# Down projection of a hybrid encoder layer: eleven pairs of contraction blocks in four groups instead of three

## The chip, the cores and the metric

The kernel computes one encoder layer in float32 on one core of a Trainium2 chip. The metric is the device time of one execution in microseconds (us). The engines in the text: PE is TensorE (matmuls), DVE is VectorE, ACT is ScalarE, POOL is GpSimd, and SP is SyncE, which here only waits and issues DMAs.

## The reference, cut to what matters

The layer norms its input, projects it, mixes it (windowed attention and a state-space scan), and ends in a feed-forward part with a short convolution. The change touches only the last matrix product and what follows it:

```python
D_MODEL = 1024; SEQ = 2048; D_FF = 2816
def rmsnorm(x, g):
    xf = x.astype(jnp.float32)
    xf = xf * lax.rsqrt(jnp.mean(xf * xf, axis=-1, keepdims=True) + EPS)
    return (xf * g.astype(jnp.float32)).astype(x.dtype)
...
    h2 = rmsnorm(x, norm_ffn_pre)
    gate = h2 @ w_ffn_gate
    up = h2 @ w_ffn_up
...
    f = jax.nn.gelu(gate) * up
    return x + rmsnorm(f @ w_ffn_down, norm_ffn_post)
```

`f` is 2048 x 2816 and `w_ffn_down` 2816 x 1024.

## The kernel before

**The product as seven products.** The gate, up and down projections are done as 2 x 2 block products with seven multiplications instead of eight (`OPS = 7`). In the down projection the two halves of the contraction are the rows 0 to 1407 and 1408 to 2815 of `w_ffn_down`, each 11 blocks of 128. Block k of the one half and block k of the other are one *pair*; there are `PAIRS` = 11. The two halves of the outputs are columns 0 to 511 and 512 to 1023, and the two halves of the tokens are two row tiles of 128.

**Units.** The work of the tail goes in *units* `u`. The 44 units before the down projection (`UNITS`) are those of gate and up. A down unit is 256 tokens (two row tiles) by all 1024 outputs by the pairs of one *group*. A group is a run of pairs (`DOWN_PAIRS`, 3, 4 and 4 of them), and each group goes over all eight token blocks (`DOWN_PER = 8`): group 0 is the units v = 0 to 7 (v is u less `UNITS`), group 1 v = 8 to 15, group 2 v = 16 to 23.

**A unit on PE.** Each of the seven products of a unit is, for every pair of the group, three matmuls of 128 x 512 columns (`added_products`, L527 to L529: high by high, high by low, low by high, since each float32 operand is split in two float32r parts). So a unit of s pairs is 21 s matmuls.

**What feeds a unit.** The stationary side `a` comes from `f`: SP loads two halves (`load_half`), POOL forms four sums of them (`sum_one`, `sum_three`, `sum_two`, `sum_four`, L1317 to L1337), ACT takes the high part (`split_a`, L1648), DVE the low part (`split_a`, L1898). There is one buffer for each of the seven `a`, so `split_a(u + 1, j)` follows product j of unit u. All of this has a width of 128 times the pairs of the group: 384 or 512 elements.

**What a unit leaves.** DVE and POOL add the banks into `y` (`dn_y`, four blocks of 512). DVE does `add_six` (L2086), `add_seven` (L2093), `add_c11` (L2098), `down_c12` (L2109), `down_c21` (L2118); POOL adds `u_two` into one block in group 0 and into three blocks in the later groups (L1369), and then `p_five` (L1372). None of these depends on the number of pairs. In all groups but the last, SP stores `y` to the DRAM scratch `down_sums` (`store_sums`, L1221); in all groups but the first it loads it again ahead of the unit (`load_sums`, L1229). `add_seven` waits for that load, and product 6 waits for `add_seven` (`y_dd`).

**The last group** also does the norm and the residual of the unit before: ACT squares (`square_row`, L1727), POOL takes the root in three small steps for each row tile (`row_root`, L1377 to L1381), and DVE scales and adds the residual (`finish_row`, L2126 and L2130, each 128 x 1024), twice a unit.

**A turn.** Between two groups the moving side `b` (the weights of the group's pairs, 7 x s pieces of 128 x 512) is made new: ACT's `split_b` (L1661), DVE's `split_b` (L1904) and `difference_two` (L1948), POOL's `down_t_one`, `down_t_three`, `down_t_four` (L1349, L1355, L1361). There is one buffer for each piece, so this falls in the last unit of the old group and the first of the new one, written out by hand in `turn_down` (from group to group) and `turn_to_down` (from gate and up to group 0). The order on every engine is fixed by the code; engines meet only in semaphores.

Of the kernel before, what the change touches and what calls it, by code (L numbers as in the profile page):

```python
# [514 lines left out]
PER_PASS = 2 * PAIRS  # L515
UNITS = 2 * PER_PASS
OPS = 7
DOWN_PAIRS = (3, 4, 4)
DOWN_FIRST = (0, 3, 7)
DOWN_PER = TOK // (2 * P)  # L520
DOWN_UNITS = len(DOWN_PAIRS) * DOWN_PER
ALL_UNITS = UNITS + DOWN_UNITS


# [428 lines left out]
def stage_tail(nc, attn_scratch, y_scratch, gate_scratch, w_glu, b_glu, w_attn, w_ssm, merged_scratch, w_out, gain, x, x_mid, ffn_gain, feat_late, w_gate, w_up, conv_w, conv_b, f_scratch,  # L953
# [3 lines left out]
    with ExitStack() as ctx:  # L957
# [80 lines left out]
        b_lo_ready = m.sem("gu_b_lo_ready")  # L1038
# [31 lines left out]
        d_scaled_ready = m.sem("dn_scaled_ready")  # L1070
# [103 lines left out]
        def _(sync):  # L1174
# [5 lines left out]
            def load_half(n):  # L1180
# [9 lines left out]
                if u >= UNITS:  # L1190
                    g, pair = down(u)
                    sync.wait_ge(f_stored, (PAIRS + (7 if g == 0 else PAIRS)) * 16)
                    ks = slice(DOWN_FIRST[g], DOWN_FIRST[g] + DOWN_PAIRS[g])
                    sync.dma_start(raw[:, n % 3, 0:DOWN_PAIRS[g]].rearrange("p k e c -> p k (e c)"),
                                   f_halves[h][:, ks, pair * 2 * P:(pair + 1) * 2 * P]).then_inc(raw_in[n % 3], 16)
# [12 lines left out]
            def load_down_weights(g, k):  # L1208

                sync.wait_ge(b_lo_ready, pairs_before(g + 2) * OPS)  # L1210
                for h in range(2):
                    sync.dma_start(feat_raw[:, h * KHALF + k], down_halves[h][:, DOWN_FIRST[g] + k])\
                        .then_inc(w_in, 16)
# [8 lines left out]

            def load_sums(u):
                v = u - UNITS
                if v < 2 * DOWN_PER + 2:
                    sync.wait_ge(y_stored, (v - 1) * 16)
                else:
                    sync.wait_ge(d_scaled_ready, 2 * (v - 1 - 2 * DOWN_PER))
                sync.dma_start(y_of(u).rearrange("p e n c -> p (e n c)"), down_sums[down(u)[1]])\  # L1229
                    .then_inc(y_in[v % 2], 16)  # L1230

# [40 lines left out]

            for n in range(2 * UNITS, 2 * ALL_UNITS + 6):
                u = n // 2
                now = u - 2 - UNITS
                if n < 2 * ALL_UNITS:
                    load_half(n)
                if n == 2 * UNITS + 1:
                    store(2 * PAIRS - 2)
                elif n == 2 * UNITS + 4:  # L1280
                    store(2 * PAIRS - 1)
                if n % 2 == 0 and 1 <= now <= 2 * DOWN_PER:
                    store_sums(UNITS + now - 1)
                    if now + 1 >= DOWN_PER:
                        load_sums(UNITS + now + 1)
                if n % 2 and 0 <= now < 2 * DOWN_PER and now % DOWN_PER in range(1, 5) \
                        and now % DOWN_PER - 1 < DOWN_PAIRS[now // DOWN_PER + 1]:
                    load_down_weights(now // DOWN_PER + 1, now % DOWN_PER - 1)
                if n % 2 and now > 2 * DOWN_PER:
                    if now + 1 < DOWN_UNITS:  # L1290
                        load_sums(UNITS + now + 1)
                    store_rows(UNITS + now - 1)
                    if now + 1 < DOWN_UNITS:
                        load_rows(UNITS + now + 1)
                if n % 2 and now == 2 * DOWN_PER:
                    sync.wait_ge(b_lo_ready, pairs_before(5) * OPS)
                    sync.wait_ge(pn.stored, TILES * 16)
                    sync.dma_start(d_gain.rearrange("p a b -> p (a b)"), row_broadcast(ffn_post_gain))\
                        .then_inc(d_gain_in, 16)
                    for e in range(2):  # L1300
                        load_rows(UNITS + now + e)
# [176 lines left out]
        def _(pe):  # L1478
# [112 lines left out]

            for u in range(UNITS, ALL_UNITS):
                for j in SECOND if turns(u) else range(OPS):
# [3 lines left out]
        def _(act):  # L1597
# [117 lines left out]
            def square_row(u, e):  # L1715
                v, t = u - UNITS, 2 * down(u)[1] + e
                if e == 0:
                    act.wait_ge(y_c11, v + 1)
                    act.wait_ge(y_c12, v + 1)
                else:  # L1720
                    act.wait_ge(y_c21, v + 1)
                    act.wait_ge(y_p_five, v + 1)
                if t >= 2:
                    act.wait_ge(d_sum_ready, t - 1)
                else:
                    act.wait_ge(b_lo_ready, pairs_before(5) * OPS)
                act.activation(d_scaled[:, e].rearrange("p a b -> p (a b)"), y_of(u)[:, e].rearrange("p a b -> p (a b)"),  # L1727
                               ACT.Square, accum_out=d_stat[:, e, 0:1]).then_inc(d_square_sum, 1)

# [1853 lines left out]
```

## Time and profile before

| | us |
|---|---|
| median of 3 timed runs | 2686.94 (2684.64 to 2687.8) |
| the profiled execution's own time | 2680.28 |
| its span, first to last instruction | 2678.5 |
| PE busy | 2561.4 (96%) |
| DVE busy | 1774.1 (66%) |
| ACT busy | 976.9 (36%) |
| POOL busy | 1141.5 (43%) |

The busy shares are means over the whole program. The down projection is its last sixth: its first matmul starts at 2204.20 us, the last unit's matmuls end at 2666.9 us. Where the boundary of a unit is given in the text, it is found by counting matmuls of L527 to L529 (63 for a unit of three pairs, 84 for one of four).

### The profile page before, as it was taken

How to read it: one execution, taken by the hardware profiler on the slowest of the kernel's cores; microseconds unless marked ns; L12 is line 12 of the kernel's file. 1: busy time of each engine (PE TensorE's matmuls, PEld its weight loads, DVE VectorE, ACT ScalarE, POOL GpSimd, SP SyncE). 2: the span in 40 equal slices, each digit the busy share in tenths (PEclk: the TensorE clock that was granted, in tenths of full speed). 3: DMA queues.
4: the chain of work that ended last, by engine and by line, in shares of the span. 5: the costliest groups of instructions: out<-in, count | busy, mean ns of one | idle time of the engine just before them, and what ended most of it. 6: DMA issues, size and time to landing. Idle time of an engine off the chain costs nothing. (4 is left out here: it accounts for less than half of the span.)

```text
span 2678.5 us, 33897 instructions
## 1 busy us (share of the span) xinstructions
PE 2561.4 (96%) x11854; PEld 2070.6 (77%) x11854; DVE 1774.1 (66%) x2292; ACT 976.9 (36%) x1770; POOL 1141.5 (43%) x1236
## 2 busy tenths in 40 slices
PE   7999899899999799999989999999999998999898
PEld 6887566688887588878878888877888886778776
DVE  5212786677897175554687766787776776675898
ACT  5221776512211250123353333343333343432432
POOL 2073000388783000012244354425434445677798
PEclk9999999999999899999999999999999999999999
DMA  6484878644527746465434222223222214455365
GB/s 216 131 291 115 163 159 224 204 136 145 164 94 216 171 147 215 176 161 164 145 100 153 74 89 87 87 70 119 76 82 92 83 57 163 145 201 197 142 198 187
DMA packets 321489, 390.93 MB, mean 146 GB/s; under 512 B 52272, under 2 KB 255024, under 8 KB 313008
## 3 DMA queue, kind: packets, MB, share of 16 engines
q1 hardware_dynamic: 266272, 304.35, 37.4%
q10 hardware_dynamic: 49088, 50.91, 5.8%
q0 software_dynamic: 5968, 33.56, 3.7%
q8 instruction: 96, 1.57, 0.3%
q14 instruction: 65, 0.53, 0.1%
HBM read 255.07 MB, written 133.69 MB: 145 GB/s over the span
## 5 line engine op out<-in xcount | busy, mean ns | idle before, releaser
L527 PE MATMUL tl_banks<-gu_b_hi,gu_a_hi 128*128 128x512 f32 x1848 | 728.5, 394 | 44.2 <-DVE gu_b_lo L1904 25.6
L528 PE MATMUL tl_banks<-gu_b_hi,gu_a_lo 128*128 128x512 f32 x1848 | 724.4, 392 | 0.0
L529 PE MATMUL tl_banks<-gu_b_lo,gu_a_hi 128*128 128x512 f32 x1848 | 723.9, 392 | 0.0
L527 PEld LDWEIGHTS tl_banks<-gu_b_hi,gu_a_hi 128*128 128x128 f32 x1848 | 350.0, 189 | 132.4 <-issue 29.9
L1898 DVE TENSOR_TENSOR gu_a_lo<-gu_raw,gu_a_hi 128x512 fp32r<-128x512 f32 (+1 forms) x340 | 317.5, 934 | 141.4 <-ACT gu_a_hi L1648 141.4
L529 PEld LDWEIGHTS tl_banks<-gu_b_lo,gu_a_hi 128*128 128x128 f32 x1848 | 350.0, 189 | 73.9
L528 PEld LDWEIGHTS tl_banks<-gu_b_hi,gu_a_lo 128*128 128x128 f32 x1848 | 350.2, 190 | 71.1
L1648 ACT ACTIVATE gu_a_hi<-gu_raw 128x512 fp32r<-128x512 f32 (+1 forms) x340 | 208.6, 616 | 340.2 <-PE tl_banks L529 306.4
L1317 POOL TENSOR_TENSOR gu_s_one<-gu_raw 128x512 f32<-128x512 f32 (+1 forms) x68 | 95.9, 1411 | 227.1 <-DVE gu_a_lo L1898 196.2
L1330 POOL TENSOR_TENSOR gu_raw<-gu_s_one,gu_raw 128x512 f32<-128x512 f32 (+1 forms) x68 | 97.4, 1433 | 152.1 <-DVE gu_a_lo L1898 151.6
L3492 POOL TENSOR_TENSOR bases<-gs_states,bases 128x512 f32<-128x512 f32 (+2 forms) x90 | 111.7, 1241 | 65.5 <-POOLq L3513 42.3
L1337 POOL TENSOR_TENSOR gu_s_one<-gu_raw 128x512 f32<-128x512 f32 (+1 forms) x68 | 98.4, 1447 | 95.2 <-DVE gu_a_lo L1898 94.1
L146 PE MATMUL pi_banks<-pi_feat_hi,pi_w_hi 128*128 128x512 f32 (+1 forms) x344 | 131.3, 382 | 6.1 <-DVE pi_feat_lo L331 6.1
L1898 DVE TENSOR_TENSOR gu_a_lo<-gu_s_one,gu_a_hi 128x512 fp32r<-128x512 f32 (+1 forms) x136 | 109.8, 807 | 39.9 <-ACT gu_a_hi L1648 39.2
L1388 POOL TENSOR_TENSOR gu_conv<-gu_conv,gu_gate 128x512 f32<-128x512 f32 (+1 forms) x66 | 97.1, 1473 | 86.7 <-DVE gu_gate L1975 36.2
L2022 DVE SCALAR_TENSOR_TENSOR gu_conv<-gu_gate,gu_taps,gu_conv 128x1023 f32<-128x1023 f32 (+1 forms) x88 | 131.4, 1493 | 3.1
L1648 ACT ACTIVATE gu_a_hi<-gu_s_one 128x512 fp32r<-128x512 f32 (+1 forms) x136 | 83.7, 616 | 127.0 <-PE tl_banks L529 90.5
L148 PE MATMUL pi_banks<-pi_feat_lo,pi_w_hi 128*128 128x512 f32 (+1 forms) x344 | 130.1, 378 | 0.0
L147 PE MATMUL pi_banks<-pi_feat_hi,pi_w_lo 128*128 128x512 f32 (+1 forms) x344 | 129.9, 378 | 0.0
L1904 DVE TENSOR_TENSOR gu_b_lo<-feat_raw,gu_b_hi 128x512 fp32r<-128x512 f32 x133 | 112.3, 895 | 8.1 <-ACT gu_b_hi L1661 8.1
L3492 DVE TENSOR_TENSOR bases<-gs_states,bases 128x512 f32<-128x512 f32 (+2 forms) x90 | 116.2, 1291 | 2.3
L794 POOL DMA_DIRECT2D br_rows<-gates x16 | 8.6, 539 | 249.3 <-DMA merged<-br_rows 125.5
(299 smaller groups left out, 5170.2 us busy)
## 6 DMA issues: line engine op xcount, KB each, us to landing
gu_raw<-in_w_ffn_gate SPq DMA_DIRECT2D x44, 512.0 KB, 3.8
gu_raw<-in_w_ffn_up SPq DMA_DIRECT2D x44, 512.0 KB, 3.8
gs_w_raw<-in_w_in SPq DMA_DIRECT2D x40, 512.0 KB, 4.7
gates<-gs_gate_out ACTq DMA_DIRECT2D x64, 256.0 KB, 2.8
br_rows<-gates POOLq DMA_DIRECT2D x16, 1024.0 KB, 7.1
down_sums<-dn_y SPq DMA_DIRECT2D x16, 1024.0 KB, 5.8
gu_raw<-f SPq DMA_DIRECT2D x32, 512.0 KB, 3.8
dn_y<-down_sums SPq DMA_DIRECT2D x16, 1024.0 KB, 5.0
```

The costliest lines, as they stand in the source:

```text
L146: pe.matmul(out, w_hi, x_hi, start=first, stop=False)
L147: pe.matmul(out, w_lo, x_hi, start=False, stop=False)
L148: return pe.matmul(out, w_hi, x_lo, start=False, stop=last)
L527: pe.matmul(out, w_hi, x_hi, start=first, stop=False, skip_group_check=again)
L528: pe.matmul(out, w_lo, x_hi, start=False, stop=False, skip_group_check=again)
L529: return pe.matmul(out, w_hi, x_lo, start=False, stop=last, skip_group_check=again)
L1337: pool.tensor_tensor(s_one[:, ks], raw_half(u, 1)[:, ks, 0], raw_half(u, 0)[:, ks, 0], ALU.subtract)\
L1648: act.activation(a_hi[:, j, 0:pairs_of(u)], a_source(u, j), ACT.Copy).then_inc(a_hi_ready, 1)
L1898: dve.tensor_tensor(a_lo[:, j, ks], a_source(u, j), a_hi[:, j, ks].bitcast(F32), ALU.subtract)\
L1904: dve.tensor_tensor(b_lo[:, j, k], b_source(p, j, k), b_hi[:, j, k].bitcast(F32), ALU.subtract)\
L2022: dve.scalar_tensor_tensor(out=out, in0=gate[:, e, j:j + size], scalar=weight[j], in1=out, op0=ALU.mult, op1=ALU.add).then_inc(tap, 1)
L3492: engine.tensor_tensor((by_re, by_im)[n], source, factor, ALU.mult).then_inc(done, 1)
```

## The change

The eleven pairs are cut as 2, 3, 3, 3. The group count goes from three to four and the down units from 24 to 32; the places that meant "the last group" by `2 * DOWN_PER` now use `DOWN_LAST`. No other line changes. The line numbers of the changed kernel are one higher from L519 on.

```diff
-DOWN_PAIRS = (3, 4, 4)
-DOWN_FIRST = (0, 3, 7)
+DOWN_PAIRS = (2, 3, 3, 3)
+DOWN_FIRST = (0, 2, 5, 8)
 DOWN_PER = TOK // (2 * P)
 DOWN_UNITS = len(DOWN_PAIRS) * DOWN_PER
+DOWN_LAST = DOWN_UNITS - DOWN_PER
...
-                if v < 2 * DOWN_PER + 2:
+                if v < DOWN_LAST + 2:
                     sync.wait_ge(y_stored, (v - 1) * 16)
                 else:
-                    sync.wait_ge(d_scaled_ready, 2 * (v - 1 - 2 * DOWN_PER))
+                    sync.wait_ge(d_scaled_ready, 2 * (v - 1 - DOWN_LAST))
...
-                if n % 2 == 0 and 1 <= now <= 2 * DOWN_PER:
+                if n % 2 == 0 and 1 <= now <= DOWN_LAST:
                     store_sums(UNITS + now - 1)
...
-                if n % 2 and 0 <= now < 2 * DOWN_PER and now % DOWN_PER in range(1, 5) \
+                if n % 2 and 0 <= now < DOWN_LAST and now % DOWN_PER in range(1, 5) \
                         and now % DOWN_PER - 1 < DOWN_PAIRS[now // DOWN_PER + 1]:
                     load_down_weights(now // DOWN_PER + 1, now % DOWN_PER - 1)
-                if n % 2 and now > 2 * DOWN_PER:
+                if n % 2 and now > DOWN_LAST:
...
-                if n % 2 and now == 2 * DOWN_PER:
-                    sync.wait_ge(b_lo_ready, pairs_before(5) * OPS)
+                if n % 2 and now == DOWN_LAST:
+                    sync.wait_ge(b_lo_ready, pairs_before(2 + len(DOWN_PAIRS)) * OPS)
...
-                    act.wait_ge(b_lo_ready, pairs_before(5) * OPS)
+                    act.wait_ge(b_lo_ready, pairs_before(2 + len(DOWN_PAIRS)) * OPS)
```

In numbers of instructions: the matmuls stay 88 x 21 = 1848 (8 units by 11 pairs), and so do the pieces of `b` (77). The `a` splits and sums become one third more and narrower; the additions into `y`, the stores of `down_sums` (16 to 24) and its loads (16 to 24) grow by eight units; there is one more turn.

What DVE does in one unit of the last group, before. `gu_a_lo` is the low part of `a`, `dn_y` the two buffers of `y`, `tl_banks` PSUM, `dn_scaled` and `dn_rows` the norm and the residual rows.

```order
L2126 SCALAR_TENSOR_TENSOR dn_scaled<-dn_y_9874,dn_stat,dn_gain_rows 128x1024
L2130 TENSOR_TENSOR dn_rows<-dn_rows,dn_scaled 128x1024
L2093 TENSOR_TENSOR dn_y_9873<-dn_y_9873,tl_banks 128x512
L1898 TENSOR_TENSOR gu_a_lo<-gu_raw,gu_a_hi 128x512
L2086 TENSOR_TENSOR gu_u_two<-gu_u_two,tl_banks 128x512
...
L2098 TENSOR_TENSOR dn_y_9873<-dn_y_9873,tl_banks 128x512
L1898 TENSOR_TENSOR gu_a_lo<-gu_raw,gu_a_hi 128x512
L2109 TENSOR_TENSOR dn_y_9873<-dn_y_9873,tl_banks 128x512
L1898 TENSOR_TENSOR gu_a_lo<-gu_s_one,gu_a_hi 128x512
L2118 TENSOR_TENSOR dn_y_9873<-dn_y_9873,tl_banks 128x512
```

The same place now, in the fourth group:

```order
L2127 SCALAR_TENSOR_TENSOR dn_scaled<-dn_y_9874,dn_stat,dn_gain_rows 128x1024
L2131 TENSOR_TENSOR dn_rows<-dn_rows,dn_scaled 128x1024
L2094 TENSOR_TENSOR dn_y_9873<-dn_y_9873,tl_banks 128x512
L1899 TENSOR_TENSOR gu_a_lo<-gu_raw,gu_a_hi 128x384
L2087 TENSOR_TENSOR gu_u_two<-gu_u_two,tl_banks 128x512
...
L2099 TENSOR_TENSOR dn_y_9873<-dn_y_9873,tl_banks 128x512
L1899 TENSOR_TENSOR gu_a_lo<-gu_raw,gu_a_hi 128x384
L2110 TENSOR_TENSOR dn_y_9873<-dn_y_9873,tl_banks 128x512
L1899 TENSOR_TENSOR gu_a_lo<-gu_s_one,gu_a_hi 128x384
L2119 TENSOR_TENSOR dn_y_9873<-dn_y_9873,tl_banks 128x512
```

The order is the same; the `a` splits are 384 wide instead of 512, and everything else keeps its width.

DVE in the turn from gate and up to group 0, before. `gu_b_lo` is the low part of `b`, `feat_raw` the weights, `gu_gate` the output of the last up unit.

```order
L1904 TENSOR_TENSOR gu_b_lo<-feat_raw,gu_b_hi 128x512 x3
L1948 TENSOR_TENSOR feat_raw<-feat_raw 128x512 x3
L1975 TENSOR_TENSOR gu_gate<-gu_gate,gu_p_five 128x512
L1980 TENSOR_TENSOR gu_gate<-gu_u_two,tl_banks 128x512
L1985 TENSOR_TENSOR gu_gate<-gu_u_two,tl_banks 128x512
L1898 TENSOR_TENSOR gu_a_lo<-gu_raw,gu_a_hi 128x384
```

And now:

```order
L1905 TENSOR_TENSOR gu_b_lo<-feat_raw,gu_b_hi 128x512 x2
L1949 TENSOR_TENSOR feat_raw<-feat_raw 128x512 x2
L1976 TENSOR_TENSOR gu_gate<-gu_gate,gu_p_five 128x512
L1981 TENSOR_TENSOR gu_gate<-gu_u_two,tl_banks 128x512
L1986 TENSOR_TENSOR gu_gate<-gu_u_two,tl_banks 128x512
L1899 TENSOR_TENSOR gu_a_lo<-gu_raw,gu_a_hi 128x256
```

Each batch of `b` work has two pieces instead of three; the two additions that read the banks of the last up unit stand where they stood. In the turns after groups 0, 1 and 2 the batches have three pieces instead of four.

## Rows read from the trace of the kernel before

**Rows 1.** The page: the chain of waits that ended last, by engine.

```profile
PE 36%; DVE 7%; POOL 4%; issue 1%; DMA 0%; ACT 0%; POOLq 0%; SPq 0%; ACTq 0%; DVEq 0%
```

**Rows 2.** Busy time by stretch (us), with clock, DMA share and rate: down projection.

```profile
core 0: us, PE busy (x) PEld busy (x) DVE busy (x) ACT busy (x) POOL busy (x), PEclk, DMA share, GB/s
2187.88:2231.62 43.74, 33.88 (x136) 26.21 (x135) 40.06 (x49) 22.47 (x42) 25.14 (x21) 0.93 0.16 55
2246.17:2317.57 71.40, 71.40 (x317) 59.12 (x315) 37.39 (x50) 28.23 (x55) 41.01 (x35) 1.00 0.52 182
2319.61:2365.35 45.74, 37.74 (x139) 28.07 (x138) 43.13 (x47) 24.09 (x45) 25.79 (x17) 0.89 0.29 104
2365.35:2479.60 114.25, 114.25 (x505) 94.63 (x504) 63.91 (x78) 33.75 (x57) 85.17 (x58) 1.00 0.60 216
2482.32:2529.07 46.75, 39.55 (x157) 30.42 (x156) 41.59 (x49) 23.02 (x42) 28.73 (x17) 0.93 0.35 121
2529.07:2549.86 20.79, 19.39 (x86) 15.63 (x85) 16.32 (x17) 8.93 (x16) 20.24 (x17) 1.00 0.50 183
2549.86:2647.70 97.84, 96.44 (x422) 78.47 (x421) 89.39 (x81) 36.26 (x65) 91.89 (x71) 1.00 0.64 210
2647.70:2666.90 19.20, 19.20 (x85) 15.58 (x83) 16.67 (x16) 5.06 (x9) 17.12 (x14) 1.00 0.68 219
2666.90:2678.50 11.60, 0.00 (x0) 0.00 (x0) 5.71 (x5) 1.15 (x2) 4.20 (x7) 0.59 0.22 90
```

**Rows 3.** Timeline of DVE, last group (start us, us, instruction, [idle before]).

```profile
2562.31 2.30 DVE L2126 SCALAR_TENSOR_TENSOR dn_scaled<-dn_y,dn_stat,dn_gain_rows 128x1024 f32<-128x1024 f32 x1 [0.71 <-POOL dn_stat L1381]
...
2575.47 1.18 DVE L1898 TENSOR_TENSOR gu_a_lo<-gu_s_one,gu_a_hi 128x512 fp32r<-128x512 f32 x1
...
2581.88 2.30 DVE L2126 SCALAR_TENSOR_TENSOR dn_scaled<-dn_y,dn_stat,dn_gain_rows 128x1024 f32<-128x1024 f32 x1 [0.71 <-POOL dn_stat L1381]
```

**Rows 4.** Timeline of POOL, last group.

```profile
2576.82 1.30 POOL L1317 TENSOR_TENSOR gu_s_one<-gu_raw 128x512 f32<-128x512 f32 x1 [0.72 <-DVE gu_a_lo L1898]
...
2581.29 0.55 POOL L1381 TENSOR_TENSOR dn_stat<-dn_stat,dn_consts 128x1 f32<-128x1 f32 x1
```

**Rows 5.** Last group, by form (count | busy us, mean ns | idle us before, releaser).

```profile
L1898 DVE TENSOR_TENSOR gu_a_lo<-gu_raw,gu_a_hi 128x512 fp32r<-128x512 f32 x25 | 27.3, 1091 | 4.0 <-ACT gu_a_hi L1648 4.0
...
L1323 POOL TENSOR_TENSOR gu_raw<-gu_raw 128x512 f32<-128x512 f32 x5 | 8.1, 1624 | 0.4
```

**Rows 6.** The same view of group 0 (2246 to 2300).

```profile
L1323 POOL TENSOR_TENSOR gu_raw<-gu_raw 128x384 f32<-128x384 f32 x4 | 4.1, 1016 | 0.3
...
L1898 DVE TENSOR_TENSOR gu_a_lo<-gu_raw,gu_a_hi 128x384 fp32r<-128x384 f32 x20 | 17.8, 889 | 14.6 <-ACT gu_a_hi L1648 14.6
```

**Rows 7.** Timeline of DVE, turns into group 0 and into group 2.

```profile
2205.34 0.68 DVE L1985 TENSOR_TENSOR gu_gate<-gu_u_two,tl_banks 128x512 f32<-128x512 f32 x1
...
2488.40 3.58 DVE L1904 TENSOR_TENSOR gu_b_lo<-feat_raw,gu_b_hi 128x512 fp32r<-128x512 f32 x4
...
2492.50 4.68 DVE L1948 TENSOR_TENSOR feat_raw<-feat_raw 128x512 f32<-128x512 f32 x4
...
2498.81 6.88 DVE L1904 TENSOR_TENSOR gu_b_lo<-feat_raw,gu_b_hi 128x512 fp32r<-128x512 f32 x4
...
2507.31 2.48 DVE L1904 TENSOR_TENSOR gu_b_lo<-feat_raw,gu_b_hi 128x512 fp32r<-128x512 f32 x4
```

**Rows 8.** Timeline of POOL, a unit of group 1.

```profile
2434.40 4.63 POOL L1369 TENSOR_TENSOR dn_y<-dn_y,gu_u_two 128x512 f32<-128x512 f32 x3 [3.00 <-DVE gu_u_two L2086]
2439.11 1.29 POOL L1372 TENSOR_TENSOR dn_y<-dn_y,gu_p_five 128x512 f32<-128x512 f32 x1
```

**Rows 9.** The page: DMA issues (count, KB each, median us to landing).

```profile
down_sums<-dn_y SPq DMA_DIRECT2D x16, 1024.0 KB, 5.8
...
dn_y<-down_sums SPq DMA_DIRECT2D x16, 1024.0 KB, 5.0
```

**Rows 10.** Busy time in the ten us after the longest stop of PE in turn 2.

```profile
2518.00:2528.00 10.00, 5.22 (x12) 3.02 (x11) 6.19 (x8) 4.03 (x7) 7.71 (x7) 0.71 0.62 206
```

## The prediction

> **What bounds the kernel now.** The chain of waits gives PE 36% of the span, DVE 7% and POOL 4% [rows 1]; that is a mean over many stages, so the stage of the change is read by itself. I cut the down projection into turns and steady stretches and asked for the busy time of each [rows 2]. In the steady stretch of group 0 PE is busy for all of 71.40 us; that is five units of 63 matmuls, so a matmul costs 71.40 / 315 = 0.2267 us and a unit of three pairs 14.28 us. In group 1 it is 114.25 us for six units of 84, again 0.2267 us, 19.04 us a unit. So there PE is the bound. In the last group five units take 97.84 us, 19.57 each, 0.53 over PE's own 19.04, with DVE busy for 91% and POOL for 94% of it: that group stands at the edge where DVE and POOL take over. In the three turns (43.74, 45.74 and 46.75 us) DVE is busy for about 90% and PE waits for the new `b`.
>
> **The ledger.** The matmuls don't change in number: 1848 x 0.2267 = 418.9 us before and after. All else is excess over it. From the first down matmul (2204.20) to the end (2678.5) there are 474.3 us, so 55.4 us of excess. I split it by the windows [rows 2]. A turn window runs from the end of the old unit's first product (3 s matmuls for s pairs, 0.68 s us) to the end of the new group's first unit; PE's own work in it is six old products and one new unit.
> - Turn into group 0: 43.74 - (6 x 2.72 + 14.28) = 13.1, and 0.3 in the unit behind it.
> - Turn 1 (three pairs to four): 45.74 - (6 x 2.04 + 19.04) = 14.5.
> - Turn 2 (four to four): 46.75 - (6 x 2.72 + 19.04) = 11.4.
> - Units 17 to 23 and the tail: 20.79 + 97.84 + 19.20 + 11.60 - 7 x 19.04 = 16.1.
>
> **Term 1, the turns.** They become four, with fewer pairs each. In turn 2 DVE's work for four pairs is two batches at 3.6 us, the differences 4.7, one batch of 6.9, three at 2.5 [rows 7] and a last one, paced by POOL, that I put at 5: about 31 us, 7.8 a pair. One pair fewer takes this off, and the narrower `a` splits and sums in the window some 1.3. I add 0.4, since the path POOL's third differences, its four additions, ACT's `keep_one` shrinks less than DVE's and will end last for one piece. So a turn of three pairs after three lasts 46.75 - 7.8 - 1.3 + 0.4 = 38.0 us; PE's own work is 6 x 2.04 + 14.28 = 26.5, the excess 11.5. There are two of these (into groups 2 and 3). The turn from two pairs to three comes from turn 1: 45.74 - 8.2 - 1.2 = 36.3, less 6 x 1.36 + 14.28 = 22.4, is 13.9. The turn into group 0 loses one pair, 7.2 us with the narrower splits, but DVE has there the last addition of the up unit, at 2205.34 [rows 7], 1.1 us behind PE's last product for it (2204.20). It can come forward by no more than that, while the work ahead of it shrinks by 2.6, so 1.5 of the gain is lost: 43.74 - 7.2 + 1.5 = 38.0, less 6 x 2.72 + 9.52, is 12.2. Sum 12.2 + 0.3 + 13.9 + 11.5 + 11.5 = 49.4, against 39.3 before: +10.1. A pair in a turn may be worth 6.5 to 8.5 us, which moves the sum by 4 either way.
>
> **Term 2, the last group.** The period of 19.57 us is a loop through two engines. DVE begins `finish_row` at 2562.31, goes through its additions, the other `finish_row` and the `a` splits 2 to 5, and ends split 5 at 2576.65 [rows 3]; only then may POOL overwrite `s_one`: `sum_one` at 2576.82, `sum_three`, and the three steps of `row_root`, ending at 2581.84 [rows 4]; that releases DVE's next `finish_row` at 2581.88. 14.34 + 5.02 + the two handovers = 19.57. Of this, what gets narrower is four splits, `sum_one` and `sum_three`. A split is 1.09 us at 512 beside a busy POOL and 0.89 at 384; `sum_three` is 1.62 and 1.02 [rows 5, 6]. Four splits give 0.8, `sum_one` 0.3, `sum_three` 0.5: the loop becomes 18.0 us. Nothing else in it knows the number of pairs. PE's own time for a unit falls to 14.28 us, so it waits 3.7 us in each. Bounds: a loss of 1.0 to 2.2 us, 17.4 to 18.6. Five periods take 90.0 for 97.84. The first and the last unit and the tail (51.59) hold the same additions and roots; I take 1.8 off. 139.8 - 7 x 14.28 = 39.8 us of excess, against 16.1: +23.7.
>
> POOL and DVE slow each other here. The Trainium skill (SBUF — State Buffer, "Who interferes with whom") says that a DVE instruction with two SBUF inputs and a GpSimd one that reads SBUF hold a shared port in turn, each for its whole length. The trace agrees in direction: a split is 0.89 us on average beside a partly idle POOL, 1.09 beside a full one. By that rule what counts is the sum of both engines' narrowed work, and the loop would lose nearer 2.2 us than 1.6: 17.4, that is 3 us less in all. I keep the path.
>
> **Term 3, the steady units of groups 0 to 2.** I cost them at nothing over PE's time, 9.52 us for two pairs and 14.28 for three. What covers this: DVE was busy 37.39 of 71.40 and POOL 41.01 with three pairs and one `u_two` addition [rows 2]. In groups 1 and 2 POOL has three such additions. They take 4.63 us and `p_five` 1.29 behind `add_six` [rows 8], so 6.8 us from the start of `add_six` to the end. `add_six` comes after the fourth product, 8.4 us into a unit of 14.28, so `y` and `u_two` are free at 15.2, up to 16.0 where DVE is in the way; ACT's next `keep_one` wants `u_two` one product into the next unit, at 16.4. That is narrow, but a late `keep_one` has three more products before PE needs it. POOL's sum is four sums, three additions and `p_five`, 4.4 + 4.8 + 1.3 = 10.5 of 14.28. The added store and reload of `y` go on SP's queue: store 5.8 us, then the reload 5.0 [rows 9], in order, and with them the second half of the next `a`. From the end of a unit that is about 2 + 5.8 + 5.0 = 13 us; `add_seven` needs it at 14.28 + 6.1. In group 0 the unit is 9.52 us and `y` must be stored when the third product of the unit after next ends: about 11 + 6 against 19.04 + 4.1. If the cover went, it would cost what the rival below says. Bounds: 0 to +10 us.
>
> **Sum.** 49.4 + 39.8 = 89.2 against 55.4: +33.8. On the profiled execution's own 2680.28 us that is 2714; its time is 6.7 us under the median of the shown runs (2686.94), so for a median I forecast 2721 us.
>
> **Rivals.**
> - *The support scales with the pairs* (not slower). If the turns cost by the pair (13.1 x 2/3, 14.5 x 3/4, 11.4 x 3/4 twice: 37.1 with the 0.3) and the last group keeps up with PE at 14.28 a unit (16.1), the excess is 53.2, 2 us less than before: 2685. It decides at a last-group loop of 14.3 us. For it: the `a` work does scale. Against it: of the 19.57 us only six instructions narrow [rows 3, 4, 5], and DVE's scaling alone is two instructions of 2.30 us in each unit, whatever its pairs.
> - *The DMA falls behind.* Units of groups 0, 1 and 2 that also fetch weights move 2.6 MB in 9.52 us or 3.9 MB in 14.28, 275 GB/s, where the trace has 182 to 216 at a share of 0.52 to 0.64 [rows 2]. If 216 were the ceiling, three units a group would be 2.6 or 3.9 us longer: 3 x 2.6 + 6 x 3.9 = +31, 2752. Against it: 0.52 x 275 / 182 = 0.79 is still under 1. A part of this, with POOL's narrow place in groups 1 and 2, would be +10: 2731.
> - *The clock.* After its long stop in turn 2 PE has a granted clock of 0.71 over 10 us, 2.9 us of full speed lost [rows 10], the granted level being half (1.2 for 2.4 GHz) for part of it. PE will now stop in every unit of the last group. One such loss a unit gives PE 14.28 + 2.9 = 17.2, still under 18.0, and costs nothing; two give 20.1, 2.1 x 7 = +15: 2736. The Trainium skill (TensorE: Matmul & The Clock Gate, "HAM oscillation — how this bites in real kernels") tells of a kernel that drops to half clock in every step of such a loop; here rows of before have stops of 0.3 us a unit and a clock of 1.00.
> - *The change doesn't do what it says*: the order shows the matmuls regrouped and nothing lost, so I leave this out.
>
> **How the numbers follow.** Forecast 0.74; part or all of the DMA and POOL case 0.13; clock 0.07; support scales 0.06. The forecast's own range from the bounds (turns 4, last group 3, steady 0 to 10) is 2714 to 2738. I stretch it downwards for a cheaper loop and upwards for the DMA and the clock: 2709 to 2740. What can be told from no change here is 0.2%, 5.4 us. Slower 0.94; same 0.03; faster 0.03, both out of the last rival.
>
> **What the profile after would show.** Right: 63 matmuls of the last group every 17.4 to 18.6 us with POOL and DVE over 90% busy, PE 79%; group 0 at 9.52 and groups 1 and 2 at 14.28 us a unit with PE at 100%; four turn windows of about 38, 36, 38 and 38 us. Wrong: a last group at 14.3; a group 0 or 1 with PE below 97% (term 3); turns under 34 or over 41 us (term 1); a clock below 0.95 in the last group.

## The result, and the profile after

The changed kernel takes 2713.34 us (median of 4 runs, 2708.2 to 2717.54) against 2685.79 for the kernel before in the same session: a ratio of 1.0099, 95% interval 1.0084 to 1.0113. It is 27.6 us slower. Its profiled execution took 2714.65 us, with a span of 2712.8.

From the page of the changed kernel: PE's busy time, the chain that ended last, and the first group of matmuls.

```profile
PE 2568.8 (95%) x11854; PEld 2072.7 (76%) x11854; DVE 1814.2 (67%) x2388; ACT 994.6 (37%) x1842; POOL 1184.9 (44%) x1300
...
PE 36%; DVE 6%; POOL 5%; issue 1%; ACT 0%; DMA 0%; POOLq 0%; SPq 0%; ACTq 0%; DVEq 0%
...
L528 PE MATMUL tl_banks<-gu_b_hi,gu_a_hi 128*128 128x512 f32 x1848 | 731.4, 396 | 62.9 <-DVE gu_b_lo L1905 33.3
```

The chain is nearly that of [rows 1]; such a mean hides what happened. PE's idle time ahead of L528 is where the time shows (44.2 us before). The stretches of the down projection tell where, in the columns of [rows 2]: turn into group 0, steady group 0, turn, steady group 1, the two other turns, then unit 25, units 26 to 30, unit 31 and the tail.

```profile
2195.96:2230.34 34.38, 28.30 (x115) 21.92 (x114) 28.55 (x40) 17.45 (x35) 17.45 (x18) 0.95 0.16 55
2239.96:2297.08 57.12, 57.12 (x254) 47.30 (x252) 38.71 (x61) 30.78 (x68) 38.20 (x37) 1.00 0.63 222
2288.92:2325.68 36.76, 27.42 (x100) 19.55 (x99) 34.67 (x41) 18.91 (x37) 21.86 (x15) 0.91 0.34 118
2340.24:2425.92 85.68, 85.68 (x379) 70.95 (x378) 58.55 (x78) 31.22 (x60) 68.61 (x52) 1.00 0.70 252
2413.68:2452.09 38.41, 30.53 (x118) 23.55 (x117) 35.02 (x42) 18.07 (x35) 25.42 (x17) 0.91 0.32 115
2540.11:2578.22 38.11, 31.19 (x118) 23.98 (x117) 34.52 (x41) 18.08 (x35) 25.11 (x17) 0.87 0.33 115
2578.22:2595.44 17.22, 15.07 (x65) 11.83 (x63) 13.29 (x17) 7.86 (x16) 16.74 (x16) 0.99 0.69 256
2595.44:2682.17 86.73, 74.09 (x316) 58.35 (x315) 79.18 (x81) 32.51 (x65) 81.45 (x71) 1.00 0.68 223
2682.17:2698.06 15.89, 14.73 (x64) 11.56 (x62) 15.08 (x14) 3.80 (x7) 14.02 (x12) 1.00 0.66 197
2698.06:2712.84 14.78, 0.00 (x0) 0.00 (x0) 7.02 (x8) 2.30 (x4) 7.45 (x9) 0.62 0.35 143
```

Read it from the PE column: 57.12 of 57.12 and 85.68 of 85.68, so the steady units of groups 0 and 1 cost PE's own time (9.52 and 14.28 us each). In the last group five units take 86.73 us, 17.35 each, and PE is busy for 14.8 of them; DVE is at 91% and POOL at 94%, as before. The ledger of excess over the matmuls' 418.9 us:

| us | before | forecast | after |
|---|---|---|---|
| turn into group 0 | 13.1 | 12.2 | 8.5 |
| the other turns | 14.5, 11.4 | 13.9, 11.5, 11.5 | 14.3, 11.9, 11.6 |
| second units of groups | 0.3 | 0.3 | 0.7 |
| last group and tail | 16.1 | 39.8 | 34.7 |
| sum | 55.4 | 89.2 | 81.7 |

From its first matmul to the end the down projection is 500.6 us against 474.3, +26.3. The span grew by 8 us more than that, since the down projection starts at 2212.28 instead of 2204.20, behind code that the change leaves alone. Over the 14 profiled kernels of this study that start lies anywhere between 2204.20 and 2215.14: it is wander of one execution. The median difference of 27.6 us agrees with the ledger, not with the difference of the two spans.

### The profile page after: what moved, and what is told of

Its sections match the earlier page's. It is cut to its first block and busy times, and to the rows that moved or that the text cites. A ratio compares the mean times of both kernels' runs of the same rounds, so it can differ in the third digit from the quotient of the medians.

```text
span 2712.8 us, 34385 instructions
## 1 busy us (share of the span) xinstructions
PE 2568.8 (95%) x11854; PEld 2072.7 (76%) x11854; DVE 1814.2 (67%) x2388; ACT 994.6 (37%) x1842; POOL 1184.9 (44%) x1300
## 5 line engine op out<-in xcount | busy, mean ns | idle before, releaser
L528 PE MATMUL tl_banks<-gu_b_hi,gu_a_hi 128*128 128x512 f32 x1848 | 731.4, 396 | 62.9 <-DVE gu_b_lo L1905 33.3
L528 PEld LDWEIGHTS tl_banks<-gu_b_hi,gu_a_hi 128*128 128x128 f32 x1848 | 350.7, 190 | 155.1 <-issue 51.6
L1899 DVE TENSOR_TENSOR gu_a_lo<-gu_raw,gu_a_hi 128x512 fp32r<-128x512 f32 (+2 forms) x380 | 330.3, 870 | 145.8 <-ACT gu_a_hi L1649 145.7
L1649 ACT ACTIVATE gu_a_hi<-gu_raw 128x512 fp32r<-128x512 f32 (+2 forms) x380 | 216.3, 572 | 329.4 <-PE tl_banks L530 283.5
L1318 POOL TENSOR_TENSOR gu_s_one<-gu_raw 128x512 f32<-128x512 f32 (+2 forms) x76 | 97.6, 1285 | 235.4 <-DVE gu_a_lo L1899 191.2
L1331 POOL TENSOR_TENSOR gu_raw<-gu_s_one,gu_raw 128x512 f32<-128x512 f32 (+2 forms) x76 | 102.5, 1349 | 140.8 <-DVE gu_a_lo L1899 139.9
L1899 DVE TENSOR_TENSOR gu_a_lo<-gu_s_one,gu_a_hi 128x512 fp32r<-128x512 f32 (+2 forms) x152 | 117.3, 772 | 44.3 <-ACT gu_a_hi L1649 44.3
L1338 POOL TENSOR_TENSOR gu_s_one<-gu_raw 128x512 f32<-128x512 f32 (+2 forms) x76 | 100.0, 1315 | 90.5 <-DVE gu_a_lo L1899 88.8
L1370 POOL TENSOR_TENSOR dn_y<-dn_y,gu_u_two 128x512 f32<-128x512 f32 x80 | 132.4, 1680 | 13.1 <-DVE gu_u_two L2087 13.1
L1649 ACT ACTIVATE gu_a_hi<-gu_s_one 128x512 fp32r<-128x512 f32 (+2 forms) x152 | 87.0, 572 | 131.5 <-PE tl_banks L530 90.3
```

The costliest lines, as they stand in the source:

```text
L528: pe.matmul(out, w_hi, x_hi, start=first, stop=False, skip_group_check=again)
L1318: pool.tensor_tensor(s_one[:, ks], raw_half(u, 0)[:, ks, 1], raw_half(u, 1)[:, ks, 1], ALU.add)\
L1370: pool.tensor_tensor(y[:, e, half], y[:, e, half], u_two[:], ALU.add).then_inc(y_u_two, 1)
L1649: act.activation(a_hi[:, j, 0:pairs_of(u)], a_source(u, j), ACT.Copy).then_inc(a_hi_ready, 1)
L1899: dve.tensor_tensor(a_lo[:, j, ks], a_source(u, j), a_hi[:, j, ks].bitcast(F32), ALU.subtract)\
```

## The experiments

Two accounts of the last group were tested. The *path* is the forecast's: a loop from DVE's splits over POOL's `sum_one`, `sum_three` and `row_root` back to DVE's `finish_row`. The *sum* says that DVE and POOL hinder each other, so that all the work of both engines counts that gets wider or narrower, on the path or not. Medians and intervals stand where a kernel was timed; the rest were profiled once, and are read by the period of a last-group unit in their trace. That period repeats well: it is 19.57, 19.57 and 19.58 us in three kernels with the same last group of four pairs, and 17.35 in both with three.

### Other cuts of the eleven pairs

The edits change the table of pairs (with `DOWN_FIRST`, and for a first group of four pairs the wait on `f_stored` at L1192, from 7 to 8):

```diff
-DOWN_PAIRS = (3, 4, 4)
+DOWN_PAIRS = (4, 4, 3)      # e1_443
+DOWN_PAIRS = (4, 3, 4)      # e7_434
+DOWN_PAIRS = (2, 2, 3, 4)   # e2_2234
+DOWN_PAIRS = (3, 3, 3, 2)   # e10_3332
```

> Three groups of 4, 4 and 3 pairs: the narrow last group alone, without a fourth group. Excess over the matmuls in the down part (55.4 us before, 81.7 after). Theory (the loss is the last group's loop of about 17.4 us, whatever the group count): last group 34.7 as in the changed kernel, turn into group 0 about 17.7 (a pair in that turn is worth 9 to 11 us: 34.4 at two pairs, 43.7 at three, so 53 at four), turn 4 to 4 pairs 11.4, turn 4 to 3 pairs about 8: 72 in all, +17 us, about 2702. Rival (the loss comes with the fourth group, by its turn and its stores and reloads): the last group at 14.3 a unit and an excess near before's, within 5 us of 2686.

> Three groups of 4, 3 and 4 pairs, to see whether the ledger adds up: turn into four pairs 17.7 (as 4, 4, 3 will show), four to three 8, three to four 15.1, last group 16.1: 57, +2 us against 55.4 before. If a turn's excess belonged to the new group alone, whatever the old one, four to three would be 11.7 and the sum 61.

> Four groups of 2, 2, 3 and 4 pairs: the fourth group alone, the last group as wide as before. Theory: last group 16.1 us of excess as before, turns 8.5 (into two pairs), 10.9 (two to two), 14.3 (two to three), 15 (three to four): 65, +10 us, about 2696, if the two-pair units with three POOL additions keep 9.52 us. POOL has there about 9.5 us of work (four sums at 0.8, three additions at 1.6, one at 1.4), so it may be 9.6 to 10.5 a unit, up to +7 more. Rival (the fourth group carries the loss): +25 or more, about 2712.

> Four groups of 3, 3, 3 and 2 pairs: the last group narrower still. Its period: 19.57 us at four pairs, 17.35 at three. Sum theory with the widths alone (four POOL sums 0.28 each, seven DVE splits 0.13 each a pair): 17.35 - 2.0 = 15.3 at two pairs, against PE's 9.52; excess of the last group about 34.7 + 7 x (4.76 - 2.0) = 54. Path theory (three sums or splits of it on the path): 16.0 to 16.4. If the loop were tied to PE it would follow PE down to 12.6.

Measured:

| cut | time, us | ratio (95%) | excess | turns | last-group unit | last group and tail |
|---|---|---|---|---|---|---|
| 3,4,4 (before) | 2685.8 | | 55.4 | 13.1, 14.5, 11.4 | 19.57 | 16.1 |
| 4,3,4 | 2688.71 | 1.0012 (1.0000 to 1.0023) | 59.2 | 19.3, 5.8, 17.5 | 19.57 | 16.1 |
| 4,4,3 | 2701.28 | 1.0062 (1.0042 to 1.0082) | 72.7 | 19.3, 11.3, 6.7 | 17.35 | 35.1 |
| 2,3,3,3 (after) | 2713.34 | 1.0099 (1.0084 to 1.0113) | 81.7 | 8.5, 14.3, 11.9, 11.6 | 17.35 | 34.7 |
| 2,2,3,4 | 2718.35 | 1.0113 (1.0093 to 1.0134) | 88.4 | 8.5, 9.6, 19.6, 17.6 | 19.58 | 16.1 |
| 3,3,3,2 | 2733.72, one run | | 103.2 | 13.1, 9.4, 11.6, 5.9 | 16.2 | 61.7 |

Each ratio is to the kernel before as it was timed beside that cut. The last two columns hold most of the answer. Three cuts end on four pairs and all have 16.1 us there; two end on three pairs and have 35.1 and 34.7, with three groups or with four. So some 19 of the change's 26 us come from making the last group one pair narrower, and have nothing to do with there being a fourth group. This is the stretch of units 18 to 22 of 4,4,3, within 0.1 us in every column that of the changed kernel:

```profile
2579.37:2666.11 86.74, 74.03 (x317) 58.35 (x316) 79.20 (x81) 32.51 (x65) 81.46 (x71) 1.00 0.68 223
```

The 4,4,3 cut came out as expected, and 4,3,4 near it. The other two were misses. For 2,2,3,4 I had 65 to 72 us of excess, since its last group is the good one; that group is indeed 16.1, but its second group of two pairs, with all the stores and loads, does not run at 9.52 us a unit but at 11.0 to 13.2, which makes 15 us of excess in six units. The other part of the miss is in its turns into groups 2 and 3, 19.6 and 17.6 us for the 14.3 and 15 expected; the first of these begins in the last two-pair unit, which takes 16.8 us. SP's queue in the two-pair units (start, length, instruction):

```profile
2331.22 0.33 SPq L1222 DMA_DIRECT2D down_sums<-dn_y  x1
2339.16 0.32 SPq L1230 DMA_DIRECT2D dn_y<-down_sums  x1
2339.58 0.37 SPq L1195 DMA_DIRECT2D gu_raw<-f  x1
```

and POOL at the same place:

```profile
2341.66 1.36 POOL L1373 TENSOR_TENSOR dn_y<-dn_y,gu_p_five 128x512 f32<-128x512 f32 x1
2345.63 0.74 POOL L1318 TENSOR_TENSOR gu_s_one<-gu_raw 128x256 f32<-128x256 f32 x1 [2.61 <-issue]
```

and the busy time of that stretch, two units:

```profile
2326.20:2349.70 23.50, 20.08 (x86) 15.47 (x85) 14.14 (x25) 7.58 (x18) 17.35 (x17) 1.00 0.80 297
```

It is a ring over SP. The store of `y` leaves at 2331.22; the load into the other `y` waits until that store has landed and goes at 2339.16, 7.9 us later; behind it in the same queue goes the second half of the next `a` (2339.58), and POOL's `sum_one` starts 6.05 us after that. Sums, additions and `p_five` end just before the next store but one. At 297 GB/s and a DMA share of 0.80 the store takes 7.9 us where the median before was 5.8 [rows 9]. So the DMA can fall behind, though not as the rival of the prediction priced it: 216 GB/s is no ceiling here, and what costs the time is one transfer waiting for the other in the queue. The changed kernel has its two-pair group first, where nothing is loaded (9.52 us a unit, as in the first group of this cut too), and in the other groups 14.28 us covers the ring (252 GB/s, share 0.70, PE at 100%). For 3,3,3,2 the sum asked for about 15.3 us a unit, the path for 16.0 to 16.4; it is 16.2, the one run that speaks for the path, and weakly, since it is also the one whose clock fell in every unit (0.87 over the five). In all cuts the period hangs weakly on the width: 19.57, 17.35 and 16.2 us for 4, 3 and 2 pairs, where PE's own time is 19.04, 14.28 and 9.52.

### The root ahead of the sums

On POOL, in the kernel before (e3) and in the changed one (e4):

```diff
+                if last:
+                    row_root(2 * q - 2)
                 if more:
                     sum_one(u + 1)
                     sum_three(u + 1)
-                if last:
-                    row_root(2 * q - 2)
```

> The kernel before, with POOL's first row_root of a unit ahead of sum_one and sum_three instead of behind them, in the last group. Theory (the period of 19.57 us is the path DVE split 5, POOL sum_one, sum_three, root, DVE finish_row): the path loses sum_one and sum_three, 2.9 us, and PE's own 19.04 us ends last: six periods 0.5 shorter, -3 us in the last group. Rival (DVE and POOL are bound by the sum of their work on the shared path): the period stays at 19.5.

> The changed kernel with the same reordering. In its last group DVE's finish_row starts right behind split 1, not at the root, so the path through ACT (c21, square, keep_one, split 0 and 1) ends last, with POOL 0.4 us behind. Theory of the path: the period goes from 17.35 to 17.0 at the least gain and no lower than 16.5: -2 to -5 us in the last group, still 2 us over PE's 14.28. Rival (the sum of DVE's and POOL's work): no change, 17.3 to 17.4.

e3: 2684.02 us (12 runs, ratio 0.9989, 0.9978 to 1.0001), which can't be told from before; the period 19.48 instead of 19.57. e4: 2711.92 us (ratio 1.0100, 1.0079 to 1.0121), period 17.74 instead of 17.35. The path, which has both sums between DVE's last split and its `finish_row`, would have gained in both. It fell as the loop that sets the period. That e4 loses 0.39 us a unit neither account had, since the sum asked for no change.

### Wider work on one engine alone

In the last group of the changed kernel POOL's four sums (e5), or the seven splits of ACT and DVE (e6), keep their old 512 columns; the rest is spare data.

```diff
+            def sum_width(u):
+                return KHALF if u >= UNITS + DOWN_LAST else pairs_of(u)
-                ks = slice(0, pairs_of(u))
+                ks = slice(0, sum_width(u))      # e5: the four sums; e6: split_width, the splits
```

> The changed kernel with POOL's four sums of a unit in the last group at 512 wide instead of 384 (the fourth block is stale and used by nobody). Period of the last group, 17.35 us in the changed kernel. Path theory: sum_one and sum_three grow by 0.7, of which POOL has 0.4 to spare: 17.6 to 17.7. Rival (all work of DVE and POOL on two SBUF inputs adds up): four sums, +1.2 to 1.4: 18.5 to 18.8.

> The changed kernel with the a splits of the last group (ACT's high part and DVE's low part) at 512 wide instead of 384, the fourth block unused. Path theory: six DVE splits at 0.13 and two of ACT at 0.1 lie on the path: 18.2 to 18.4. Rival (sum of both engines' work): seven splits at 0.13 to 0.2, +0.9 to 1.4: 18.3 to 18.8; this run tells little alone, and together with the wide sums it says how the 2.2 us that the narrow group saves a unit fall on the two engines.

e5: 2725.65 us, five units at a mean of 18.41 us. e6: 2723.73 us, 18.23. They give back 1.06 and 0.88 of the 2.2 us between 17.35 and 19.57. e6 lies in the path's range and just under the sum's. e5 is a miss for the path, which had 17.6 to 17.7, and just under what the sum asked for. Its units are uneven (16.9 to 19.8 us) for a reason not known, and its clock is 0.94, so this is the least sure of the periods.

### One more addition, from SBUF or from PSUM

Ahead of `down_c21` of each last-group unit DVE does a 128 x 512 addition that nobody reads, e8 with both inputs in SBUF, e9 with one in PSUM:

```diff
+            def spare(u):
+                dve.wait_ge(product_done, nth(u, 6))
+                dve.tensor_tensor(d_spare[:, u % 2], d_gain[:, 0], d_gain[:, 1], ALU.add)
...
+                if last:
+                    spare(u)
```

> The changed kernel with one spare DVE addition of 128x512 in each unit of the last group but its first, just ahead of down_c21, both inputs in SBUF, result used by nobody. Alone such an instruction is 0.60 us. The place is on every path of the loop (down_c21 releases ACT's square). Path theory: +0.6 a unit, 17.35 to 17.95, the same as with the second input in PSUM. Sum theory (what narrows or widens the loop is the work that DVE and POOL do on inputs in SBUF, which goes one after the other): +0.6 as well, but more than the PSUM form.

> The same spare addition with its second input in PSUM instead of SBUF, at the same place. Path theory: +0.6 a unit as with two inputs in SBUF, 17.95. Sum theory: DVE takes it while POOL goes on, so between 0 and 0.4 a unit, 17.4 to 17.75.

The path asked for about +0.6 in both, the sum for a difference between them. In the period both come to the same: 2717.03 and 2717.06 us, 18.27 us a unit, +0.92 for an instruction of 680 and 675 ns. The path had the equality right, neither had the size. The Trainium skill (SBUF — State Buffer, "Who interferes with whom") has a DVE instruction with two SBUF inputs hinder GpSimd's reads, and one with at most one SBUF input not. By that rule e9 should cost less wherever POOL reads beside the addition. In the period these two runs show no difference, and there the measurement decides. In the one POOL instruction that runs beside the addition the trace agrees with the rule. These are the addition and POOL's `sum_one`, in e8:

```profile
2654.53 0.68 DVE L2124 TENSOR_TENSOR dn_spare<-dn_gain_rows 128x512 f32<-128x512 f32 x1
2654.78 1.29 POOL L1319 TENSOR_TENSOR gu_s_one<-gu_raw 128x384 f32<-128x384 f32 x1 [0.59 <-DVE gu_a_lo L1900]
```

and in e9:

```profile
2654.94 0.68 DVE L2124 TENSOR_TENSOR dn_spare<-dn_gain_rows,tl_banks 128x512 f32<-128x512 f32 x1
2655.18 1.01 POOL L1319 TENSOR_TENSOR gu_s_one<-gu_raw 128x384 f32<-128x384 f32 x1 [0.58 <-DVE gu_a_lo L1900]
```

`sum_one` takes 1.29 us beside the addition from SBUF and 1.01 beside the one from PSUM, on average over the five units too. POOL has that time to spare: its next wait, ahead of `sum_two`, is 0.24 us in e8 and 0.44 in e9.

### Less work on one engine alone

In the changed kernel's last group, POOL's additions of `u_two` into two of the three blocks (e11), or DVE's additions of the residual (e12), become one column wide, so the output lacks the sums of the other columns. Order and waits stay.

```diff
+                    w = 1 if v >= DOWN_LAST and (e, half) != (1, 1) else BANK
+                    pool.tensor_tensor(y[:, e, half, 0:w], y[:, e, half, 0:w], u_two[:, 0:w], ALU.add)   # e11
...
+                dve.tensor_tensor(d_rows[:, t % 4, 0, 0:1], d_rows[:, t % 4, 0, 0:1], d_scaled[:, e, 0, 0:1], ALU.add)   # e12
```

> The changed kernel, but in the last group POOL's additions of u_two into the two blocks other than the last are 1 column wide instead of 512 (the output lacks these sums). The order, the waits and the number of instructions stay. In the changed kernel three such additions take 6.08 us in a unit of 17.35, so some 4 us of POOL's work goes, none of DVE's. If POOL alone sets the period, it falls to PE's own 14.28 (17.35 - 4.05 = 13.3). If DVE alone sets it (DVE is without idle time for all but 1.44 us of the unit), only what DVE gains by POOL's being quieter: 16.7 to 17.2. If both are tied to each other by their mutual waits, a part: 15.3 to 16.3. I expect the last.

> The changed kernel, but DVE's addition of the residual in finish_row is 1 column wide instead of 1024 (the output lacks it for the other columns). Order, waits and the number of instructions stay. Two such additions take 1.23 + 2.20 = 3.4 us of DVE's 17.35 in a unit of the last group, and some 3.2 of it go; nothing of POOL's work goes. If DVE's row alone sets the period, it falls to PE's own 14.28 (17.35 - 3.2 = 14.15). If POOL alone sets it (idle for 0.6 of 17.35 us), only what POOL gains by DVE's being quieter: 16.5 to 17.2. If both are tied to each other, a part: 15.0 to 16.0. I expect the last.

e11: 2705.11 us, 15.98 us a unit, -1.37. e12: 2702.86 us, 15.31, -2.04. A part in both cases, as expected for two engines tied to each other; a period set by DVE's row alone had been put at 16.7 to 17.2 us for e11. But the two parts are not alike. e12, units 26 to 30 by stretch:

```profile
2598.85:2675.40 76.55, 74.09 (x316) 58.34 (x315) 69.09 (x81) 32.49 (x65) 71.26 (x71) 1.00 0.75 247
```

e11:

```profile
2596.02:2675.90 79.88, 73.12 (x317) 58.38 (x316) 72.22 (x81) 31.94 (x65) 69.27 (x71) 1.00 0.75 242
```

DVE's idle time is 76.55 - 69.09 = 7.5 and 79.88 - 72.22 = 7.7 us in five units, 1.5 each. POOL's is 1.06 a unit in e12 and 2.12 in e11. The same reading for every kernel, per unit of the last group:

| us a unit | period | DVE busy | DVE idle | POOL idle |
|---|---|---|---|---|
| before | 19.57 | 17.88 | 1.69 | 1.19 |
| e3, root first | 19.48 | 17.48 | 2.00 | 1.31 |
| after | 17.35 | 15.84 | 1.51 | 1.06 |
| e4, root first | 17.74 | 15.68 | 2.06 | 1.30 |
| e5, wide sums (POOL) | 18.41 | 16.89 | 1.52 | 1.06 |
| e6, wide splits | 18.23 | 16.78 | 1.45 | 1.19 |
| e8, spare of SBUF | 18.27 | 16.43 | 1.84 | 2.39 |
| e9, spare of PSUM | 18.27 | 16.21 | 2.06 | 2.59 |
| e10, two pairs | 16.18 | 14.32 | 1.86 | 2.25 |
| e11, less on POOL | 15.98 | 14.44 | 1.53 | 2.12 |
| e12, less on DVE | 15.31 | 13.82 | 1.49 | 1.06 |

That a period is busy plus idle is no finding. What is one: DVE's idle stays within 1.45 to 2.06 us while the period goes from 15.3 to 19.6, and in e5 and e11, where not one DVE instruction was touched, the whole change of period (+1.06, -1.37) is in DVE's busy time. DVE's instructions got longer or shorter with the work that POOL did beside them. The reverse holds too: in e12, where not one POOL instruction was touched, POOL's idle time stays at 1.06 us and its busy time falls by the whole 2.04. It is e11 that tells the two engines apart, where POOL's idle time doubles and DVE's stays. In the changed kernel, DVE in units 26 to 30 by form (count | busy us, mean ns | idle before):

```profile
L2127 DVE SCALAR_TENSOR_TENSOR dn_scaled<-dn_y,dn_stat,dn_gain_rows 128x1024 f32<-128x1024 f32 x11 | 24.0, 2186 | 0.0
L1899 DVE TENSOR_TENSOR gu_a_lo<-gu_raw,gu_a_hi 128x384 fp32r<-128x384 f32 x25 | 20.1, 804 | 5.5 <-ACT gu_a_hi L1649 5.5
...
L1899 DVE TENSOR_TENSOR gu_a_lo<-gu_s_one,gu_a_hi 128x384 fp32r<-128x384 f32 x10 | 8.0, 804 | 1.7 <-ACT gu_a_hi L1649 1.7
```

and in e11:

```profile
L2129 DVE SCALAR_TENSOR_TENSOR dn_scaled<-dn_y,dn_stat,dn_gain_rows 128x1024 f32<-128x1024 f32 x10 | 16.6, 1656 | 0.0
L1901 DVE TENSOR_TENSOR gu_a_lo<-gu_s_one,gu_a_hi 128x384 fp32r<-128x384 f32 x10 | 5.5, 553 | 1.6 <-ACT gu_a_hi L1651 1.6
```

The same instructions, 1656 for 2186 ns and 553 for 804. So I read the last group's period as DVE's own row, each instruction as long as POOL lets it be, and a wait of about 1.5 us. This reading was made after all the runs, and none tested it forward. Taking work from DVE gives its time back nearly one for one (3.43 us of residual additions became 1.29, 2.14 less, for 2.04 gained); cutting two additions of POOL takes 2.4 us from its busy time (16.29 to 13.85; the two still last 0.87 us each) and gives 1.37. The wait can be seen in the changed kernel on DVE:

```profile
2637.74 1.08 DVE L1899 TENSOR_TENSOR gu_a_lo<-gu_raw,gu_a_hi 128x384 fp32r<-128x384 f32 x1
2639.94 0.57 DVE L1899 TENSOR_TENSOR gu_a_lo<-gu_raw,gu_a_hi 128x384 fp32r<-128x384 f32 x1 [1.11 <-ACT gu_a_hi L1649]
2640.83 0.56 DVE L1899 TENSOR_TENSOR gu_a_lo<-gu_s_one,gu_a_hi 128x384 fp32r<-128x384 f32 x1 [0.33 <-ACT gu_a_hi L1649]
2641.31 2.04 DVE L2127 SCALAR_TENSOR_TENSOR dn_scaled<-dn_y,dn_stat,dn_gain_rows 128x1024 f32<-128x1024 f32 x1
```

and on ACT, which squares the second row tile and does `keep_one` ahead of the split that DVE waits for:

```profile
2637.86 1.06 ACT L1728 ACTIVATE dn_scaled<-dn_y 128x1024 f32<-128x1024 f32 x1 [0.37 <-DVE dn_y L2119]
2638.82 0.19 ACT L1728 ACTIVATION_READ_ACCUMULATOR dn_scaled<-dn_y 128x1 f32 x1
2638.91 0.58 ACT L1674 ACTIVATE gu_u_two<-tl_banks 128x512 f32<-128x512 f32 x1
2639.39 0.52 ACT L1649 ACTIVATE gu_a_hi<-gu_raw 128x384 fp32r<-128x384 f32 x1
```

DVE's last `y` addition releases the square; the split of `a` stands behind it. `finish_row` at 2641.31 follows a split with no idle time, so the root on POOL is no longer what DVE waits for. In the kernel before it was, for 0.71 us a unit [rows 3], with 0.80 more behind ACT's splits, and in e5 it is again (0.44 and 1.01): the sum of these waits stays near 1.5 us, but not their cause.

What stays open: why an addition of 0.68 us costs 0.92 (in e8 0.33 and in e9 0.55 of it shows as more DVE idle), and why the root placed first adds 0.3 to 0.55 us of idle. No kernel was run that moves ACT's square.

## Why the prediction came out as it did

- **Sign and size.** Slower was right, and the mechanism was that of the forecast: PE no longer covers the last group's constant support, and there is one more turn. The excess grew by 26.3 us, not 33.8; both misses are of term 1 and term 2.
- **Term 1, turn into group 0: missed** (12.2 forecast, 8.5 measured; window 38.0 against 34.4). The 1.5 us lost ahead of the last up product came true: DVE waits there for PE, and the stretch up to that addition, 17.46 us before (to 2205.34, [rows 7]), shrank only to 16.52. What was mis-sized is the pair's worth behind it: 4.6 us forecast (7.2 - 2.6), 8.4 measured. In the changed kernel, DVE:

```profile
2212.48 0.69 DVE L1986 TENSOR_TENSOR gu_gate<-gu_u_two,tl_banks 128x512 f32<-128x512 f32 x1 [1.97 <-PE tl_banks L530]
...
2213.57 2.38 DVE L1905 TENSOR_TENSOR gu_b_lo<-feat_raw,gu_b_hi 128x512 fp32r<-128x512 f32 x2
```

  POOL:

```profile
2220.13 1.63 POOL L1318 TENSOR_TENSOR gu_s_one<-gu_raw 128x256 f32<-128x256 f32 x1 [4.62 <-DVE gu_a_lo L1899]
...
2222.65 2.48 POOL L1362 TENSOR_TENSOR feat_raw<-feat_raw 128x512 f32<-128x512 f32 x2
```

  and PE at the end of the window:

```profile
2227.65 0.76 PE L528 MATMUL tl_banks<-gu_b_hi,gu_a_hi 128*128 128x512 f32 x1 [5.34 <-ACT dn_y L1710]
...
2230.34 0.47 PE L528 MATMUL tl_banks<-gu_b_hi,gu_a_hi 128*128 128x512 f32 x1
```

  Before, the same batch behind the addition took 3.89 us (2206.40), `sum_one` 2.51, POOL's last differences 4.15 (2220.93), and the last product 2227.64 to 2231.62. That last one I left out wholly: it runs at half clock after the stop, 0.43 us a matmul, and three matmuls fewer are 1.3 us.
- **Term 1, the other turns: right in size.** 36.76, 38.41 and 38.11 us against 36.3, 38.0, 38.0. For turn 1 I had no rows behind the 8.2 us of a pair.
- **Term 2, the last group: right in kind, too large, and by the wrong path** (39.8 forecast, 34.7 measured). The period fell to 17.35 us, just under the lower bound of 17.4. The failed step is "what gets narrower is four splits, `sum_one` and `sum_three`", and the path that it stands on. I held `row_root`'s three steps fixed at the 2.0 us that they took before; here the first of the two takes 1.27:

```profile
2639.64 0.18 POOL L1378 TENSOR_TENSOR dn_stat<-dn_stat,dn_consts 128x1 f32<-128x1 f32 x1
2639.91 0.19 POOL L1380 TENSOR_TENSOR dn_stat<-dn_stat,dn_consts 128x1 f32<-128x1 f32 x1
2640.17 0.74 POOL L1382 TENSOR_TENSOR dn_stat<-dn_stat,dn_consts 128x1 f32<-128x1 f32 x1
```

  and DVE no longer waits for it. On DVE's row all seven splits count (7.34 us a unit before, 5.62 after: -1.72, or 0.25 each where I had 0.20 for four), the scaling is a little shorter beside a narrower POOL (2307 to 2186 ns twice: -0.24), and the idle fell by 0.18: -2.1 of the -2.2. The 0.20 came from a split of 384 columns in group 0 and one of 512 in the last group. Those two differ in width as well as in what POOL does, so they did not show that POOL slows DVE, as the prediction says; a split of 384 in the changed kernel's last group takes 0.80. What does show it is the 0.55 of e11 beside that 0.80. The lower end, which I had from the rule of the Trainium skill named in the prediction, was nearer than the path I kept; e5 and e11 agree with that rule's direction, and of e8 and e9 the length of `sum_one` does, the period doesn't. The first unit, last unit and tail gave 47.9 for a forecast of 49.8.
- **Term 3, steady units at nothing: right in the changed kernel, with thinner cover than I gave it.** The 2,2,3,4 cut shows the ring over SP at 11.0 to 13.2 us a unit; I had costed the queue in order but with the store at its median of 5.8.
- **The rivals.** *Support scales with the pairs* fell: not 14.3 but 17.35. *The DMA falls behind* did not happen here, and its ceiling of 216 GB/s is passed by the 252 of steady group 1. *The clock* did not either: granted clock 1.00 in the last group, PE's stops being 1.2 and 1.4 us in the unit shown. In the 3,3,3,2 cut each of the five units has a stop of 3.8 to 4.2 us and a clock under 0.9, 0.87 over the five; after the stop of 3.94 us shown here six matmuls run at 0.43 us each:

```profile
2661.99 0.77 PE L528 MATMUL tl_banks<-gu_b_hi,gu_a_hi 128*128 128x512 f32 x1 [3.94 <-ACT gu_u_two L1674]
...
2664.68 0.46 PE L528 MATMUL tl_banks<-gu_b_hi,gu_a_hi 128*128 128x512 f32 x1
```

  The Trainium skill (TensorE: Matmul & The Clock Gate, "HAM oscillation — how this bites in real kernels") tells of that loop; the trace of this cut, one pair narrower in its last group, agrees.
- **The total.** The profiled execution (2714.65) fell on the sum for it (2714) by two things that cancel: 7.5 us too much in the down projection, 8.1 us of wander ahead of it. The median forecast, 2721, was 7.7 us too high, about the size of the two misses.

## What to carry to other kernels

When a loop is cut into more or narrower passes, list the work of a pass that doesn't narrow: the pass that holds the most of it (here the last, with norm and residual) should be the widest, and 19 of 26 us hung on that alone. Where two engines are both over 90% busy, don't pick a path through them and price only what lies on it. Take work from each in turn; here the idle time of DVE stayed near constant in both cases and POOL's did not. Sum the whole row of that engine, and expect its instructions to lengthen and shorten with its neighbour's work. A cover that is priced with a median DMA time should be priced again at the rate that the narrower pass itself causes.

## What the runs showed of the hardware

- The same DVE instruction took 553 or 804 ns (128 x 384, two SBUF inputs) and 1656 or 2186 ns (128 x 1024) on average, in two kernels that differ only in the width of two POOL additions (after and e11). DVE's additions with one input in PSUM (128 x 512) took 671 to 690 ns each in all 14 kernels, from 2540 us on. POOL's additions of one column in e11 still took 873 ns on average beside a busy DVE, where 128x1 steps of the root take 180 to 190 ns while DVE is idle.
- A 1 MB store took 7.9 us, from its issue to the load that waits for it, at 297 GB/s and a DMA share of 0.80, against a median of 5.8 over the kernel before.
- After a stop of 3.94 us PE ran six matmuls at half level (0.43 us each), after stops of 5.34 and 7.58 us six and ten. After the stops of up to 1.4 us in the changed kernel's last group it ran at full level. In between one stop did it and another of the same length did not, as in e5, where the granted clock of units 26 to 30 is 0.94:

```profile
2672.36 0.47 PE L528 MATMUL tl_banks<-gu_b_hi,gu_a_hi 128*128 128x512 f32 x1 [2.14 <-DVE dn_y L2097]
...
2690.76 0.76 PE L528 MATMUL tl_banks<-gu_b_hi,gu_a_hi 128*128 128x512 f32 x1 [2.15 <-DVE dn_y L2097]
```

  The first matmul behind the stop takes 0.47 us in the one and 0.76, the half-level figure, in the other.
